# Another order of the side engines' work in the even mixer's projections, and four accumulation banks for the first eight jobs

**Profile.** One profiled execution on the slowest core, in us unless ns is written; L12 is line 12 of the kernel. 1 busy time (PEld: TensorE's weight loads), 2 busy tenths in 40 slices (PEclk: granted clock), 3 DMA queues, 4 the chain that ended last, 5 costly groups with the idle time before them and its releaser, 6 DMA issues.

```text
span 2209.9 us, 32685 instructions
## 1 busy us (share of the span) xinstructions
PE 2150.4 (97%) x12778; PEld 1748.2 (79%) x12778; DVE 1116.6 (51%) x1335; ACT 756.9 (34%) x997; POOL 373.5 (17%) x376
## 2 busy tenths in 40 slices
PE   7999999998988999999999999999999999999998
PEld 6888888776887888888877888887667688888887
DVE  4443445666855544344574433446665654434464
ACT  5432222353323342222353422223444443322234
POOL 2000003444541200000330000013333310000032
PEclk9999999998999999999999999999999999999999
DMA  5324322321002433333243323324323243243232
GB/s 153 95 77 113 95 76 86 87 67 38 4 4 59 124 95 88 103 96 85 88 117 91 90 86 109 95 77 115 86 76 87 65 120 99 78 113 95 74 88 86
DMA packets 365441, 192.35 MB, mean 87 GB/s; under 512 B 10015, under 2 KB 362385, under 8 KB 365345
## 3 DMA queue, kind: packets, MB, share of 16 engines
q1 hardware_dynamic: 363104, 185.10, 29.9%
q0 software_dynamic: 2224, 5.86, 0.9%
q10 hardware_dynamic: 16, 0.00, 0.0%
HBM read 188.81 MB, written 2.13 MB: 86 GB/s over the span
## 4 chain that ended last, share of the span: by engine, by line
PE 91%; DVE 4%; ACT 2%; issue 2%; POOL 1%; DMA 0%; SPq 0%; POOLq 0%; DVEq 0%; ACTq 0%
PE bank L420 25%; PE bank L422 25%; PE bank L421 25%; PE bank L1469 2%; PE bank L2114 2%; PE bank L2116 2%; PE bank L2115 2%; PE bank L831 1%; PE bank L832 1%; PE bank L833 1%; PE bank L2131 1%; PE bank L2150 1%; PE bank L2161 1%; DVE w_lo L410 1%; ACT w_hi L405 0%
## 5 line engine op out<-in xcount | busy, mean ns | idle before, releaser
L420 PE MATMUL bank<-xn_hi,w_hi 128*128 128x512 f32 x1416 | 555.0, 392 | 10.6 <-DVE w_lo L2618 5.8
L421 PE MATMUL bank<-xn_hi,w_lo 128*128 128x512 f32 x1416 | 552.6, 390 | 0.0
L422 PE MATMUL bank<-xn_lo,w_hi 128*128 128x512 f32 x1416 | 552.4, 390 | 0.0
L405 ACT CAST w_hi<-w_raw 128x2048 fp32r<-128x2048 f32 (+3 forms) x209 | 325.7, 1558 | 641.4 <-PE bank L422 560.0
L410 DVE TENSOR_TENSOR w_lo<-w_raw,w_hi 128x2048 fp32r<-128x2048 f32 (+3 forms) x207 | 423.7, 2047 | 148.0 <-ACT w_hi L405 147.2
L420 PEld LDWEIGHTS bank<-xn_hi,w_hi 128*128 128x128 f32 x1416 | 266.7, 188 | 69.2 <-DVE w_lo L2618 6.0
L421 PEld LDWEIGHTS bank<-xn_hi,w_lo 128*128 128x128 f32 x1416 | 266.8, 188 | 56.3 <-issue 1.0
L422 PEld LDWEIGHTS bank<-xn_lo,w_hi 128*128 128x128 f32 x1416 | 266.9, 188 | 55.7
L422 PE MATMUL bank<-h_lo,w_hi 128*128 128x512 f32 x704 | 273.9, 389 | 0.0
L420 PE MATMUL bank<-h_hi,w_hi 128*128 128x512 f32 x704 | 273.9, 389 | 0.0
L421 PE MATMUL bank<-h_hi,w_lo 128*128 128x512 f32 x704 | 273.9, 389 | 0.0
(11 more groups left out here) (337 smaller groups left out, 2682.5 us busy)
## 6 DMA issues: line engine op xcount, KB each, us to landing
w_raw<-in_ffn_w_gu_dram SPq DMA_DIRECT2D x176, 512.0 KB, 5.0
w_raw<-in_ffn_w_down_dram SPq DMA_DIRECT2D x64, 384.0 KB, 3.9
w_raw<-in_ffn_w_down_dram SPq DMA_DIRECT2D x64, 320.0 KB, 3.6
w_raw<-in_even_w_in_dram SPq DMA_DIRECT2D x40, 256.0 KB, 3.3
w_raw<-in_ple_w_gate_dram SPq DMA_DIRECT2D x16, 512.0 KB, 3.8
w_raw<-in_fox_w_in_dram SPq DMA_DIRECT2D x16, 512.0 KB, 4.8
w_raw<-in_even_w_out_dram SPq DMA_DIRECT2D x16, 256.0 KB, 3.3
w_raw<-in_fox_w_in_dram SPq DMA_DIRECT2D x16, 256.0 KB, 4.1
```

Of the source, the lines that this page charges most:

```text
L405: nc.scalar.copy(w_hi[slot][:, 0:tiles], w_raw[slot][:, 0:tiles]).then_inc(w_hi_ready, 1)
L420: nc.tensor.matmul(dst, w[0], hi[:, k], start=k == 0, stop=False)
L421: nc.tensor.matmul(dst, w[1], hi[:, k], start=False, stop=False)
L422: last = nc.tensor.matmul(dst, w[0], lo[:, k], start=False, stop=k == tiles - 1)
```

**Timings so far.**

| what | value |
|---|---|
| time of the profiled execution, and its span | 2211.56 us, 2209.9 us |
| TensorE busy, share of the span | 2150.4 us, 97% |
| VectorE, ScalarE, GpSimd busy | 1116.6, 756.9, 373.5 us |
| chain that ended last: TensorE's share | 91% |
| granted TensorE clock, whole run | 0.989 |
| granted clock, 392.9 to 400.5 us | 0.78, TensorE busy 4.81 of 7.60 us |
| granted clock, 510 to 520 us | 0.52, TensorE busy 10.00 of 10.00 us |
| granted clock, 540 to 550 us | 0.84, TensorE busy 6.23 of 10.00 us |
| all other stretches of 10 us from 400.5 to 570 us | 0.97 to 1.00 |
| TensorE's wait for the bonus (L1391), before 531.94 us | 1.40 us |
| matmuls of the projections start every | 0.23 us; 0.43 us at half the clock |

**Reference program.**

```python
hn = rms_norm(x, mix_norm[i])
proj = hn @ even_w_in[j]
qa, ka, va, hb = jnp.split(proj, [SWA_Q, SWA_Q + SWA_KV, SWA_COLS], axis=-1)
ya = sliding_window_attention(qa, ka, va, swa_sinks[j])     # 8 heads, 2 key heads, window 128
yb = rwkv7_time_mix(hb, rwkv_mu[j], ...)                    # 8 heads of 64; h + (shifted - h) * mu first
mixed = jnp.concatenate([ya, yb], axis=-1) @ even_w_out[j]
```

**Change tried.** The first eight jobs take four banks in turn (banks 0 to 3) instead of two, and TensorE's wait on freed banks is relaxed to match. VectorE's step is cut into the eviction (B) and the making of the low weights (W); it makes the weights of job 2 ahead of the reciprocal, and those of job 3 ahead of job 1's eviction. ScalarE rounds job 2's weights ahead of the root. The copy of the transposed probabilities is cut in its two halves (C, D), and for head pair 3 they step ahead. The fourth low values (V3) step behind F5, M7, F6 and F7; b by token (F10) ahead of job 18; the mixes 10 and 11 behind the first masks of the pair products, and the weights made at job 19 behind the start of the inverse. On GpSimd F2 steps ahead of S8, and S8 of F3.

```diff
--- before.py
+++ after.py
@@ -800,6 +800,10 @@
 
             return HB_TILES.index((t, 2 * h + q)) + 1
 
+        def in_bank(j):
+
+            return bank[j % 4 if j < HB_JOB else j % 2]
+
         def even_load(e, st, w_in):
             base = jobs.phases[st + "in"][0]
             cols = w_in.rearrange("(k p) c -> p k c", p=P)
@@ -819,14 +823,15 @@
             def groups(first, last):
 
                 for g in range(first, last):
-                    n = base + g // DT
+                    j = g // DT
+                    n = base + j
                     slot, k = n % 2, g % DT
                     if k == 0:
                         pe.wait_ge(w_ready, n + 1)
-                        pe.wait_ge(banks_free, n - 1)
+                        pe.wait_ge(banks_free, n - 2 if j in (2, 3) else n - 3 if 3 < j < 10 else n - 1)
                     if g < DT:
                         pe.wait_ge(xn_ready, DT * norm + k + 1)
-                    dst = bank[slot][:]
+                    dst = in_bank(j)[:]
                     hi, lo = w_hi[slot][:, k], w_lo[slot][:, k]
                     nc.tensor.matmul(dst, hi, xn_hi[:, k], start=k == 0, stop=False)
                     nc.tensor.matmul(dst, lo, xn_hi[:, k], start=False, stop=False)
@@ -910,7 +915,6 @@
         def even_scalar(act, st):
             base = jobs.phases[st + "in"][0]
             y0 = DT * mixers[st]
-            root(act, norms[st])
 
             def step(k):
                 n = base + k
@@ -942,23 +946,23 @@
                                          bias=swa_sink[:, 2 * a + h:2 * a + h + 1]
                                          ).then_inc(E["swa_exp_ready"], 1)
 
-            def copy_pt(a):
-                for u in range(2):
-                    blocks = 4 - u
-                    for h in range(2):
-                        act.wait_ge(E["swa_pt_ready"], 4 * a + 2 * u + h + 1)
-                        nc.scalar.copy(swa_pt[:, h, 2 * u:2 * u + 2].rearrange("p k d q -> p (k d q)")[
-                            :, 0:blocks * P], bank[6 + h][:, 0:blocks * P]).then_inc(E["swa_pt_copied"], 1)
+            def copy_pt(a, u):
+                blocks = 4 - u
+                for h in range(2):
+                    act.wait_ge(E["swa_pt_ready"], 4 * a + 2 * u + h + 1)
+                    nc.scalar.copy(swa_pt[:, h, 2 * u:2 * u + 2].rearrange("p k d q -> p (k d q)")[
+                        :, 0:blocks * P], bank[6 + h][:, 0:blocks * P]).then_inc(E["swa_pt_copied"], 1)
 
             def values_hi(a):
                 act.wait_ge(E["swa_o_done"], a + 1)
                 nc.scalar.copy(y_hi[:, a], bank[6][:]).then_inc(y_hi_ready, 1)
 
             front = rwkv_front_scalar(act, st, 0)
-            parts = {"J": step, "E": exponents, "C": copy_pt, "H": values_hi, "F": lambda k: front[k](),
+            parts = {"J": step, "E": exponents, "C": lambda a: copy_pt(a, 0), "D": lambda a: copy_pt(a, 1),
+                     "H": values_hi, "F": lambda k: front[k](), "R": lambda k: root(act, norms[st]),
                      "T": lambda k: value_rows() if k == 0 else lora()}
-            for what in ("J0 J1 T0 J2 J3 J4 E0 J5 J6 C0 J7 E1 T1 H0 J8 J9 C1 E2 J10 H1 J11 F0 J12 C2 E3 J13 H2 F1 F2 "
-                         "J14 F3 J15 F4 C3 F5 J16 H3 F6 J17 J18 F7 J19").split():
+            for what in ("J0 R0 J1 T0 J2 J3 J4 E0 J5 J6 C0 D0 J7 E1 T1 H0 J8 J9 C1 D1 E2 J10 H1 J11 F0 J12 C2 D2 E3 "
+                         "J13 H2 F1 F2 J14 F3 C3 J15 D3 F4 F5 H3 J16 F6 J17 J18 F7 J19").split():
                 parts[what[0]](int(what[1:]))
             rwkv_scalar(act, st)
 
@@ -966,14 +970,14 @@
             norm = norms[st]
             base = jobs.phases[st + "in"][0]
             y0 = DT * mixers[st]
-            inverse(dve, norm)
-            dve.wait_ge(rinv_ready, norm + 1)
-
-            def step(k):
+
+            def evict(k):
 
                 n = base + k
-                src = bank[n % 2]
+                src = in_bank(k)
                 dve.wait_ge(job_done, n + 1)
+                if k == 0:
+                    dve.wait_ge(rinv_ready, norm + 1)
                 if k == 0:
                     for g in range(2):
                         for half in range(2):
@@ -995,7 +999,14 @@
                     mm = nc.vector.tensor_tensor(hb[:, hb_tile(k - HB_JOB), 1:T + 1], src[:], rinv[:], ALU.mult)
                 if k != 1:
                     mm.then_inc(banks_free, 1)
+
+            def remainder(k):
+                n = base + k
                 split_lo(dve, n + 2, n % 2, jobs.of(n + 2))
+
+            def step(k):
+                evict(k)
+                remainder(k)
 
             def lora():
                 dve.wait_ge(banks_free, base + HB_JOB)
@@ -1078,13 +1089,14 @@
                                                ).then_inc(E["hb_mixed"], 1)
 
             front = rwkv_front_vector(dve, st, 0)
-            parts = {"J": step, "L": all_logits, "D": denominators, "V": values_lo, "M": mix,
+            parts = {"J": step, "B": evict, "W": remainder, "I": lambda k: inverse(dve, norm),
+                     "L": all_logits, "D": denominators, "V": values_lo, "M": mix,
                      "F": lambda k: front[k](), "T": lambda k: lora()}
-            for what in ("J0 J1 J2 L0 J3 J4 D0 J5 L1 J6 J7 T1 D1 V0 J8 L2 J9 M0 J10 M1 V1 D2 L3 J11 M2 J12 M3 V2 "
-                         "J13 M4 D3 M5 F0 J14 F1 F2 J15 F3 M6 F4 V3 J16 F5 M7 F6 F7 F8 J17 M8 F9 J18 M9 F10 "
-                         "J19 M10 M11").split():
+            for what in ("W0 I0 B0 W1 B1 J2 L0 J3 J4 D0 J5 L1 J6 J7 T1 D1 V0 J8 L2 J9 M0 J10 M1 V1 D2 L3 J11 M2 J12 "
+                         "M3 V2 J13 M4 D3 M5 F0 J14 F1 F2 J15 F3 M6 F4 F5 M7 F6 F7 V3 J16 F8 J17 M8 F9 F10 J18 M9 "
+                         "B19").split():
                 parts[what[0]](int(what[1:]))
-            rwkv_vector(dve, st)
+            rwkv_vector(dve, st, (lambda: (mix(10), mix(11)), lambda: remainder(19)))
 
         def even_pool(pool, st):
             base = jobs.phases[st + "in"][0]
@@ -1132,7 +1144,7 @@
 
             front = rwkv_front_pool(pool, st, 0)
             parts = {"N": normalise, "S": shift, "F": lambda k: front[k]()}
-            for what in "N0 N1 S0 S1 S2 N2 S3 S4 S5 N3 S6 F0 S7 F1 S8 F2 F3 S9 S10 S11".split():
+            for what in "N0 N1 S0 S1 S2 N2 S3 S4 S5 N3 S6 F0 S7 F1 F2 S8 F3 S9 S10 S11".split():
                 parts[what[0]](int(what[1:]))
             rwkv_pool(pool, st)
 
@@ -1786,7 +1798,7 @@
             gn_std(1)
             y_by_halves(1)
 
-        def rwkv_vector(dve, st):
+        def rwkv_vector(dve, st, late):
             y0 = DT * mixers[st]
 
             def split(q, banks, w):
@@ -1913,8 +1925,10 @@
 
             front = rwkv_front_vector(dve, st, 1)
             ab_masked(0)
+            late[0]()
             ak_masked(0)
             start_inverse(0)
+            late[1]()
             front[0]()
             level_done(0, 1)
             front[3]()
```

**Forecast.** TensorE was taken to bound this stage, losing time only to waits on other engines and the half clock after them. Terms 2 + 0 + 6.9 + 1, given as about 9.5 us off 2208.4, made 2199 us; range 2192 to 2205.

**Effect.** The edit hardly moved the run time (-0.29%).

The changed kernel takes 2202.07 us (median of ten runs, 2199.07 to 2202.80), the kernel before 2207.23 us (ten runs, 2205.89 to 2212.64) in the same series. The ratio is 0.9971, with a 95% interval of 0.9962 to 0.9981: 6.4 us faster, between 4.2 and 8.4. The ratio goes by the means of the runs (2207.93 and 2201.62 us); the medians lie only 5.2 us apart.

The account below looks back on a forecast made before the run.

Parts of the forecast that it names:

- this place: VectorE's 8.90 us stand for the fourth values: moving that piece removes TensorE waits of 1.40 and 3.77 us; together 6.9 us.
- Probabilities' copy split: Head pair 3: splitting the copy removes the 3.49 us wait, but TensorE then waits for values by token; no gain.
- Early part: Job 2's 2.82 us weight wait goes, a wait of about 2.2 us comes at the values' transposes; net gain 2 us.
- the step on the clock: Matmuls after job 2's wait cost 0.43 instead of 0.23 us, about 1.6 us more; the early change removes that.
- Mixes deferred: Pair products: their masks come about 1 us earlier, since two mixes and a split step behind them; 1 us gained.
- The other side: Waits merely move, clock falls again at the values' transposes and near the end, third place gains half; 2207 us.

**Why the prediction was right in direction and range, and which terms missed.**

The forecast was 2199 us, 9.5 us faster, in a range of 2192 to 2205. The changed kernel took 2202.07 us and is 6.4 us faster (4.2 to 8.4; by the medians 5.2). The direction and the range held; the gain is two thirds of the forecast or less, and two of its four terms missed. The terms, 2, 0, 6.9 and 1 us, add up to 9.9 and not 9.5, which changes nothing of this.

**Main cause: VectorE stood 8.90 us behind one piece of its list.** Its list had the low part of the fourth attention values ahead of job 16, and that waits for TensorE and ScalarE; the scaling of kq, b and k, the bonus and b by token stood behind it. With that piece moved behind four others, and b by token ahead of job 18, and nothing else changed, the kernel took 2198.64 us against 2207.54, ratio 0.9965 (0.9951 to 0.9979). With the whole change but this, it took 2205.93 us, ratio 0.9999 (0.9989 to 1.0010). The forecast gave this place 6.9 us: 1.40 and 3.77 us of waits and 1.7 us of half clock. From the sum for the bonus to the pair products TensorE took 27.01 and 26.88 us in two profiles of before and 19.73 in the changed kernel, so 7.2 us. This step was right in mechanism and size. No run parts the two moves. An estimate from the changed kernel's trace: b by token left behind job 18's work would end at about 536.1 us, just ahead of TensorE's turning of k at 536.34, so the first move would carry the gain; that is not shown.

**Probabilities' copy split, forecast as worth nothing: right.** The 3.49 us wait at the second transposes of pair 3 turned into one of 3.03 us at the sum of squares, for the values by token on VectorE. With ScalarE's new list alone the kernel took 2206.01 us, ratio 0.9993 with 1 inside the interval. That list also cut VectorE's stand for the fourth values to 4.78 us and with it the 1.40 us wait for the bonus, a part of the gain above that the forecast did not see here. The values were expected at 511.2 us by the clock of the trace before, and the wait at over 4 us; the sum of squares started at 508.97, 1 us of that because all before it was earlier. The estimate took the end of both halves of the values by token where TensorE needs the first to start, and carried over a weight split of 1.96 us that took 1.21 here. Before, GpSimd's product of 1.27 us had started 0.39 us ahead of the split; in the changed kernel it starts 0.43 us behind it, and it is the product that takes longer, 1.90 us. The Trainium skill, page "GPSIMD Engine Reference", section "Specifications", says that GpSimd's SBUF interfaces are shared with VectorE, with contention for VectorE instructions that read two SBUF inputs; the split reads two, and 1.96 against 1.21 us agrees.

**Early part, forecast at 2 us: the step on the clock failed.** The first eight jobs got four banks, and the weights of job 2 were made ahead of the reciprocal. The forecast had the wait of 2.82 us at job 2 move to the values' transposes and shrink to 2.2 us, since the table load of 1.28 us comes out of the shadow of a wait. That happened: 2.37 us. The Trainium skill, page "ScalarE: Activation LUTs", section "What ACT_TABLE_LOAD costs", gives about 1283 ns for the load, which the trace shows too. But the forecast let the half clock, 1.6 us of its gain, vanish with the old wait, and it came back behind the new one: the matmuls from 398.4 us on are 0.43 us apart, as they were from 397.15 on before. Of the 2 us there are 0.5 left in the trace, and with this part alone the kernel took 2206.84 against 2207.03 us, ratio 1.0000 (0.9990 to 1.0009).

**Mixes deferred, forecast at 1 us faster: no gain shown, and a loss in the trace.** The first masks did come earlier: the waits of 1.13 and 0.18 us for them are gone. But the second masks then stood behind the two mixes (0.74 and 1.75 us), TensorE waited 2.12 us for them, and the clock in the ten microseconds from 550 us was 0.56, where it is 1.00 with the mixes left ahead. The step that failed gave those second masks no price. From the pair products to the products with kf the changed kernel takes 54.12 us, before 51.73 to 51.90: 2.2 to 2.4 us lost. The other profile with deferred mixes, that of the kernel with VectorE's old order of the fourth values, has 55.82 us there, and all six profiles with the mixes ahead have 51.68 to 52.05. How much of that every execution loses is open: the slow stretch behind the new wait is seen in one profile, and such stretches differ in length. The deferral also takes something away: 29 us behind the start of the pair products the six others wait 0.53 us, with a clock of 0.66 to 0.76 in the five microseconds there, and the changed kernel does neither. With the mixes put back the kernel took 2200.69 us with the same ratio, 0.9971, so the timed runs show neither gain nor loss of this part.

**The sum again, by the trace.** Against the second profile of before, the stage up to the output projection is 296.99 − 290.62 = 6.37 us shorter: 0.52 in the early part, 0.46 from there to the sum for the bonus (GpSimd's new order, which was not run alone, lies in this piece), 7.15 to the pair products, −2.39 to the products with kf, and 0.63 behind them. That is close to the timed 6.4 (5.2 by the medians), but in part by luck, as single profiles differ by about 2 us: the last piece, from the products with kf to the output projection, took 75.66 to 78.17 us in the eight profiles, though no run changes TensorE's work there. Against the first profile it is 10.04 us, and 3.67 us of those are the first profile's own, nearly all in one stretch: it had a clock of 0.52 from 510 to 520 us, behind a wait of 3.49 us, and a second profile of the same kernel had 0.85 there behind the same wait. The forecast did not count that stretch as gain, and was right not to.

**The other side, as forecast** (waits move, the clock falls again at the values' transposes and near the end, 2207 us): both falls of the clock came. The gain from moving the fourth low values, which that way had at half, was whole, and that kept the time at 2202.

**What to carry to other kernels.**

An engine that works through a written list loses most where one piece waits and ready pieces stand behind it. Look for long idle times ahead of cheap pieces (here 8.90 us ahead of a piece of 0.69 us), ask which consumer on the bottleneck engine waits for what stands behind, and move the waiting piece down. Here one string gave as much as the whole change.

Removing a wait on the bottleneck engine gives only what is left until its next unmet need: name that need and its time before you count. When a wait merely moves, move the half clock behind it as well; and before work is deferred past one product, check the next product of the same engine (here the one with the second masks behind the one with the first).

Before a profiled difference is credited to an edit, compare it with the timed runs, and profile the kernel before twice.

**What the runs showed of the hardware that was not expected.**

The stretch at half clock behind one and the same wait differs in length between executions of one program. Behind the 3.49 us wait the clock was low from about 509.3 to 519.6 us in one profile of before (0.67 in the microsecond from 509, 0.50 up to 519, 0.71 in the next), while in the second the clock from 510 to 520 us was 0.85, which is 3 us at half. This alone moved the profiled time of the stage by 3.5 us, more than half of the measured gain. The other kernels' profiles fit. From the sum of squares to the sum for the bonus, those with the 3.49 us wait took 9.38 to 9.55 us but for the 13.04, and those with the 3.03 us wait 10.83 to 10.85 us but for 13.67 in the changed kernel with VectorE's string undone, whose clock from 510 to 520 us was 0.54. The two long ones are the executions of 2211.56 and 2211.65 us, the slowest of the eight. The Trainium skill, page "TensorE: Matmul & The Clock Gate", section "What's actually happening", says that the number of matmuls at the low clock at a kernel's start varies from run to run of the same kernel; the two profiles show the like in its middle, with 13.04 against 9.55 us for the same work.

The length of a wait alone does not tell whether the clock falls. It fell behind 2.37 us at the values' transposes and 2.12 us at the second masks, and it stayed at 1.00 behind 1.71 and 1.72 us at the second logits of pair 2. But in the profile of before it was also 0.63 from 580 to 584 us, where the only wait near is one of 0.53 us among small 64x64 products:

```profile
578.53 1.95 PE L1233 MATMUL bank<-head_ones,bk 128*128 128x2 f32 x16
581.00 3.62 PE L1469 MATMUL bank<-m_x,a_lev 64*64 64x64 f32 x64 [0.53 <-POOL a_lev L2032]
...
580.00:584.00 4.00, 3.47 (x61) 3.38 (x62) 4.00 (x10) 0.58 (x1) 3.11 (x3) 0.63 0.02 4
```
